# A decoder layer on 8 cores: the FFN's groups of chunks reordered, and the last but one tile's finished rows given out elsewhere

**Trace summary.** One profiled execution on the slowest core, in us unless ns is written; L12 is line 12 of the kernel. 1 busy time (PEld: TensorE's weight loads), 2 busy tenths in 40 slices (PEclk: granted clock), 3 DMA queues, 4 the chain that ended last, 5 costly groups with the idle time before them and its releaser, 6 DMA issues.

```text
span 884.1 us, 12507 instructions; the slowest of 8 cores (876.1 to 884.1 us)
## 1 busy us (share of the span) xinstructions
PE 824.0 (93%) x4192; PEld 398.4 (45%) x4192; DVE 441.0 (50%) x676; ACT 294.5 (33%) x573; POOL 73.6 (8%) x81
## 2 busy tenths in 40 slices
PE   1888999999999589999999999999999999999995
PEld 1333694444467234443444444444444444444442
DVE  2366566788855447774833323332333233334557
ACT  3373136567873334442311111111111111114454
POOL 6001003274000000000010000100000000000000
PEclk9988959999999899999999999999999999999998
DMA  8982374007895994454687000470000910001124
GB/s 188 257 229 48 48 120 73 1 1 119 168 150 89 152 170 72 74 96 83 112 127 118 1 0 1 59 121 1 1 0 1 143 37 1 1 1 49 48 96 191
DMA packets 84542, 71.78 MB, mean 81 GB/s; under 512 B 60512, under 2 KB 68704, under 8 KB 84224
## 3 DMA queue, kind: packets, MB, share of 16 engines
q0 software_dynamic: 20608, 40.01, 26.9%
q1 hardware_dynamic: 63872, 30.96, 15.3%
HBM read 82.01 MB, written 8.39 MB: 102 GB/s over the span
## 4 chain that ended last, share of the span: by engine, by line
PE 85%; DMA 6%; DVE 4%; issue 2%; ACT 1%; POOL 1%; DVEq 0%; ACTq 0%; POOLq 0%; SPq 0%
PE psB L532 39%; PE psA L532 38%; DMA sb_w_glu<-w_in 4%; DMA sb_PT<-sb_P 2%; PE psB L655 1%; PE psA L656 1%; PE psB L656 1%; PE psA L655 1%; PE psA L757 1%; PE psB L757 1%; DVE sb_hs1w L1204 1%; ACT sb_junk L879 1%; DVE sb_tbd L1265 0%; DVE sb_h L1422 0%; DVE sb_a L1222 0%
## 5 line engine op out<-in xcount | busy, mean ns | idle before, releaser
L1422 DVE TENSOR_TENSOR sb_h<-psB,sb_h 128x512 f32<-128x512 f32 x111 | 75.7, 689 | 79.2 <-PE psB L532 79.2
L879 ACT ACTIVATE sb_junk<-sb_h 128x1024 bf16<-128x1024 f32 x63 | 66.5, 1055 | 80.8 <-DVE sb_h L1422 64.4
L532 PE MATMUL psA<-sb_hnT,sb_wg 128*128 128x512 bf16 x360 | 85.0, 379 | 1.5 <-DMA sb_hnT<-sb_hs 1.5
L532 PE MATMUL psB<-sb_wd,sb_hmid 128*128 128x512 bf16 x357 | 85.2, 379 | 1.1 <-DVE sb_hmid L1555 1.1
L1555 DVE TENSOR_TENSOR sb_hmid<-psB,sb_sg 128x512 bf16<-128x512 f32 x44 | 30.4, 691 | 111.1 <-PE psB L532 107.7
L1555 DVE TENSOR_TENSOR sb_hmid<-psA,sb_sg 128x512 bf16<-128x512 f32 x44 | 30.4, 691 | 110.1 <-PE psA L532 99.7
L1128 ACT ACTIVATE sb_sg<-psA 128x512 f32<-128x512 f32 x45 | 26.8, 597 | 172.4 <-PE psA L532 172.4
L1128 ACT ACTIVATE sb_sg<-psB 128x512 f32<-128x512 f32 x43 | 25.7, 597 | 172.8 <-PE psB L532 171.6
L532 PE MATMUL psB<-sb_hnT,sb_wu 128*128 128x512 bf16 x352 | 83.2, 379 | 0.0
L532 PE MATMUL psA<-sb_hnT,sb_wu 128*128 128x512 bf16 x352 | 83.1, 379 | 0.0
L532 PE MATMUL psA<-sb_wd,sb_hmid 128*128 128x512 bf16 x347 | 82.9, 379 | 0.0
(11 more groups left out here) (184 smaller groups left out, 1003.2 us busy)
## 6 DMA issues: line engine op xcount, KB each, us to landing
out<-sb_yb SPq DMA_DIRECT2D x15, 512.0 KB, 2.7
sb_h<-x SPq DMA_DIRECT2D x8, 512.0 KB, 13.1
sb_h<-x POOLq DMA_DIRECT2D x8, 512.0 KB, 38.9
sb_wg<-ffn_w_gate_up POOLq DMA_DIRECT2D x2, 1536.0 KB, 15.0
sb_wu<-ffn_w_gate_up POOLq DMA_DIRECT2D x2, 1536.0 KB, 24.4
sb_wd<-ffn_w_down POOLq DMA_DIRECT2D x2, 1536.0 KB, 32.6
sb_wg<-ffn_w_gate_up POOLq DMA_DIRECT2D x2, 1280.0 KB, 13.1
sb_wu<-ffn_w_gate_up POOLq DMA_DIRECT2D x2, 1280.0 KB, 20.9
```

The source lines that it names most:

```text
L532: i = pe.matmul(out, lhsT=l, rhs=r, start=(j == 0), stop=(j == m - 1))
L879: i = act.activation(out=junk[:], in_=k.h[:, g, :], func=AF.Square, accum_out=k.stat_t[:, si, g:g + 1])
L1422: i = dve.tensor_tensor(out=k.h[:, g, hf * 512:(hf + 1) * 512], in0=b.f32(), in1=k.h[:, g, hf * 512:(hf + 1) * 512], op=ALU.add)
```

**Starting point.**

| what | value |
|---|---|
| time, median of 3 runs | 886.26 us (885.76 to 887.72) |
| profiled execution | 885.15 us, span of its slowest core 884.1 us |
| spans of the 8 cores | 876.1 to 884.1 us |
| TensorE matmuls | busy 824.0 us, 93% of the span |
| VectorE | busy 441.0 us, 50% |
| ScalarE | busy 294.5 us, 33% |
| waits of TensorE for transposed attention weights (sb_PT) | 13.7 us in 3 waits, the longest 10.3 us |
| wait of TensorE for hidden chunks (sb_hmid) | 1.1 us, once |

**Computes.**

```python
h = x + concat([conv_group(z), gmlp_group(z)]) @ w_out    # z = rmsnorm(x) @ w_in + b_in
h = h + cross_attention(rmsnorm(h), rmsnorm(mem))          # 4 heads, 256 memory tokens
g, u = split(rmsnorm(h) @ w_gate_up)                       # 1024 -> 2 x 2816
h = h + (silu(g) * u) @ w_down                             # 2816 -> 1024
y = rmsnorm(h)
```

**Change tried.** The groups become 5, 5, 6 and 6 chunks, and the three loops over the first group's chunks follow. In the last but one step the six chunks of the last step come after sums 1 to 6 (before: five chunks after sums 1, 2, 4, 5 and 6). The scale factors of rows 10 and 11 are made one by one, not as a pair. VectorE gives out rows 8 and 9 right after sums 5 and 6 of the last but one step, ahead of the chunk there (before: after sums 6 and 7), and rows 10 and 11 ahead of sums 1 and 3 of the last step (before: 1 and 2).

```diff
-FFN_GROUPS = [(0, 6), (6, 6), (12, 5), (17, 5)]
+FFN_GROUPS = [(0, 5), (5, 5), (10, 6), (16, 6)]
...
     if i + 2 == len(STEPS):
-        return {1: 0, 2: 1, 4: 2, 5: 3, 6: 4}.get(r)
+        return r - 1 if 1 <= r < 7 else None
...
-    for c in range(1, 6):
+    for c in range(1, FFN_GROUPS[0][1]):
         gate_up(0, c)
...
-    for c in range(6):
+    for c in range(FFN_GROUPS[0][1]):
         gate(0, c)
...
-        if gi == 3 and t + 1 < NT2:
+        if gi == 3 and t + 2 == NT2:
+
+            finish(3, 4 * t + 2, 4 * t + 3)
+            last_stats(4 * t + 3)
+            finish(3, 4 * t + 3, 4 * t + 4)
+        elif gi == 3 and t + 1 < NT2:
             last_stats(4 * t + 3)
             finish(3, 4 * t + 2, 4 * t + 4)
...
-        dve.wait_ge(k.rstd.sem, k.rstd.count(3, g + 1 if g >= NSUB - 4 else g // 2 * 2 + 2))
+        dve.wait_ge(k.rstd.sem, k.rstd.count(3, g + 1 if g >= NSUB - 6 else g // 2 * 2 + 2))
...
-    for c in range(6):
+    for c in range(FFN_GROUPS[0][1]):
         hidden(0, c)
...
-            if gi == 3 and t > 0 and r in (1, 2):
-                rows_out(4 * t - 3 + r)
+            if gi == 3 and t > 0 and r in ((1, 3) if last else (1, 2)):
+                rows_out(4 * t - 2 + (r > 1))
             if last and r in (4, 6):
                 rows_out(4 * t + r // 2 - 2)
             accumulate(k.r2, ("DN", i, r // 2, r % 2), 4 * t + r // 2, r % 2)
+
+            if i + 2 == len(STEPS) and r in (5, 6):
+                rows_out(4 * t + r - 5)
             c = following(i, r)
             if c is not None:
                 hidden(i + 1, c)
-            if gi == 3 and not last and r >= 6:
+            if gi == 3 and t + 2 < NT2 and r >= 6:
                 rows_out(4 * t + r - 6)
```

**Effect.** New time over old: 0.9904, so faster.

The changed kernel took 878.18 us, the median of three executions (876.76 to 879.12); of the executions of both kernels, those in which one die's granted clock fell are left out. The ratio to the kernel before is 0.9904 (95% interval 0.9885 to 0.9922): of 886.5 us, 8.5 us went.

A forecast was written before the change was run, and what follows sets the result against it. The prediction took TensorE to bound the kernel nearly everywhere (busy 93% of the span). 886.3 less 3.5 us at the end and 3 us at the start of attention gave 879.8 us, range 876.8 to 883.4.

The forecast's parts named there:

- the end of the kernel: After TensorE's last sums: VectorE's lag falls from 5.2 to about 1.5 us, end some 3.5 us sooner (2.5 to 4.2).
- the start of attention: TensorE's 10.35 us wait for the first transposed attention weights, during the first group's load: 3 us back (0 to 5).
- walk through VectorE's list: At the end, VectorE's queue followed with the same durations: last sum ends about 1.5 us behind TensorE.
- the forecast's 6 us: First weight group's loads, five chunks for six: land about 6 us sooner by their medians, 26.6 against 32.6.
- the wider loads of the later groups: Later FFN groups: their wider loads come under matmuls and cost nothing.
- the earlier need for the second tile's rows: FFN's second tile, wanted a chunk sooner: its rows are transposed from 421.68 to 433.67, just in time.

**Why the prediction was right, and which of its terms were off.**

The forecast was 879.8 us (876.8 to 883.4), as 886.3 less 3.5 us at the end of the kernel and less 3 us at the start of attention. The kernel took 878.2 us. Both places were right, and both terms too small: each measured 4.3 us, the first just above its own range of 2.5 to 4.2, the second inside its 0 to 5.

**The main cause** is two separate gains of about equal size, and neither is TensorE work. With the first weight group kept at six chunks and all the rest changed, the kernel took 0.9947 of the time of before (4.7 us less); with the first group cut to five and all the rest as before, 0.9942 (5.1 us less); the whole change 0.9904 (8.5 us less). The product of the two parts is 0.9889, inside the interval of the whole (0.9885 to 0.9922).

**The end.** The forecast said that VectorE ran 5.2 us behind TensorE's last sums because finished rows and a wait for a scale factor were crowded into the last step, and that with rows 8 and 9 given out earlier, row 10 not waiting for row 11, and a last step of six chunks, a lag of about 1.5 us would be left. It fell from 5.19 to 0.90 us, on every core within 0.01. Both halves of the change are needed: the six-chunk last step alone left 3.35 us, the rows' new places alone 2.21. The forecast's walk through VectorE's list ended 0.6 us too late, and of the 3.7 us left by 5.2 less 1.5 it counted 3.5, so the term was 0.8 us too small; the walk is not written out, so which of its steps was too long stays open. The wait of 1.55 us ahead of row 10 is gone because ScalarE now makes that row's factor (at 859.58 us in the slowest core) before it begins the sum of squares of row 11 (861.19), not behind it.

**The start of attention.** The forecast said that TensorE's wait of 10.35 us for the first transposed attention weights was caused by the first group's load, and that about half of the 6 us by which a smaller load lands earlier would come back out of it, 3 us. The cause holds: with the load issued only after the first attention output, that first output had no wait, and waits of 8.56, 5.22 and 1.60 us appeared in the 36 us after the load's issue, where there had been none. The step that was off is the size of the term: not half of the earlier landing came back but most of it. From its issue to its landing the first group's last tile took 33.4 us in the four profiled kernels with six chunks in the first group and 28.2 in the two with five, about 5 us less (the forecast's 6 us set side by side medians that also held other groups' loads). The stretch from the load's issue to the FFN's first matmul averages 127.2 and 122.9 us in the same kernels: 4.3 us. The first wait gave only about 1 us of that (its mean over the cores fell from 9.7 to 8.7 us). More came from the second wait, right behind it: 2.5 us (from 3.1 to 0.55). All waits for those transposes together fell from 13.4 to 10.0 us. The other 0.9 us lies in the matmuls right behind a wait, part of which ran at the lower clock: where 16 of them took longer than the usual 3.62 us, the excess adds up to 3.2 us a core with six chunks and 2.4 with five.

What the forecast did not see is why the first wait hardly moves. While load and transposes were both under way, their queues moved packets in equal numbers (627 and 626 in 6 us before, 692 and 685 after). A first group of five chunks has 2736 packets in place of 2864, hardly fewer, but 3.93 MB in place of 4.72: most of its packets are shorter. By these counts the first transpose shares its time with about as many load packets as before, only shorter ones; it landed after 16.6 to 17.0 us with six chunks, 15.6 to 16.0 with five and 14.4 with four (means over the cores).

A first group of four chunks gave 2.7 us more, not another 4.3: the stretch was 120.2 us, in one profiled execution. The second wait had gone by then, and the first still took 7.3 us. So the gain is neither simply by bytes nor a threshold.

**What cost nothing.** The forecast had the wider loads of the later groups and the earlier need for the second tile's rows as free. From the FFN's first matmul to TensorE's last sum it was 460.8 us before and 460.7 after, and TensorE's single wait for hidden chunks was 1.1 us in both. The second tile's rows, which the forecast called just in time, had 6.5 us to spare: in the changed kernel's slowest core the last of their four transposes landed at 426.4 us, and their first matmul started at 432.94.

**What made the kernel look better still.** The one pair of traces, before and after, gives 2.5 us for attention; that this is close to the forecast's 3 is luck, for executions with the same first load differ there by up to 2.4 us, and it took the other kernels' traces to size the term. The same pair differs by 1 us ahead of the load's issue, in stretches that the change doesn't touch.

**What to carry to other kernels.**

Where a bulk load runs beside small transfers that the busiest engine waits for, cut the bytes of that load and put them into a stage that has slack; issuing the load later, at the one point tried here, only took the waits with it (887.74 us in one execution, no gain). At a kernel's end, cut the last stretch at the last matmul and the last dependent operation: if the second lags by more than its own chain needs, move other work on that engine ahead of the last step, make each scale factor by itself as soon as its input is there, and give the last step more matmuls for the rest to hide under. Check such a gain by halves: here each half alone left 2.2 or 3.4 us of a lag that both together brought to 0.9.

**What the runs showed of the hardware.**

A transpose by DMA of one block, which landed in 3.3 us at the median, took up to 21.8 us while the first group's load filled the DMA engines. Yet in the slowest core before, the first two landed before that load had ended: at 308.4 us, after which TensorE went on at 308.67, and at 320.1, while the load's last tile, issued at 287.95, landed 34.3 us later, at 322.3. So the queue of transposes is slowed and not shut out. In 6 us in which both were under way, before (300 to 306 us) and after (297 to 303), the load's queue q0 and the transposes' queue q1 moved these (packets, MB, the time that the packets took as a share of 16 engines' time):

```profile
q0 software_dynamic: 627, 0.95, 95.1%
q1 hardware_dynamic: 626, 0.16, 23.5%
...
q0 software_dynamic: 692, 0.88, 86.4%
q1 hardware_dynamic: 685, 0.17, 24.2%
```

The packets come in equal numbers, though one of the load holds 1.5 KB before (1.3 after) and one of a transpose 0.25. The Trainium skill, "DMA: Bandwidth & Descriptors", section "Queues, rings and completion order", says that each DMA engine takes turns between the queues that have work, a packet at a time; the trace agrees with taking turns, as the equal counts show.

TensorE pays for such a wait twice. In the kernel before, four stretches around the first wait were (start and end, length, TensorE's busy time and matmuls, granted clock, share of the DMA engines, GB/s):

```profile
295.00:300.00 5.00, 3.33 (x16) 1.00 1.16 149
300.00:305.00 5.00, 0.00 (x0) 0.73 1.18 185
305.00:310.00 5.00, 1.33 (x4) 0.50 1.19 182
310.00:315.00 5.00, 5.00 (x19) 0.75 1.12 170
```

TensorE stood idle from 298.3 to 308.67 us; in the stretch around its restart the granted clock was 0.50, which is 1.2 GHz in place of 2.4, and the first 16 matmuls took 5.50 us where later ones take 3.62.

The cores of one execution reach the issue of the first load 3.7 to 8.4 us apart (between 278 and 287 us, in all seven kernels that issue it at the same place), though they do the same work. Which core is the slowest, and with it the time, hangs on that spread as much as on 4 us won later: in the kernel before, the core that issued it first, at 279.4 us, ended at 876.1, and the two that issued it last, at 286.2 and 286.8, ended at 884.1 and 883.2.
